# Silu and norms moved ahead in the memory steps, five residual tiles summed on TensorE, three gate strips abreast

### What is the reference?

```python
# first block: gated recurrence and memory attention
rec = rmsnorm(rec, hgrn_norm_g[l]) * jax.nn.silu(gg...)       # output gates
h = h + jnp.concatenate([fox_out, rec], axis=-1) @ w_out[l]
mem_n = rmsnorm(mem, norm_mem_g[l])
h = h + memory_cross_attention(rmsnorm(h, norm_x_g[l]), mem_n, w_xq[l], w_xkv[l], w_xo[l])
...
# second block, end
x = x + rms_norm(mixed, mix_post_g[i])
h = rms_norm(x, ffn_pre_g[i])
gt, up = jnp.split(h @ w_gate_up[i], 2, axis=-1)
f = (jax.nn.silu(gt) * up) @ w_down[i]
x = x + rms_norm(f, ffn_post_g[i])
```

### Which lines change?

In the memory part ScalarE does the four Silus and the last head's `out_sums` ahead of the twelve steps, no longer in steps 1 and 0; VectorE does four memory sums in one place and the other four later, the last head's third normalise ahead of the gather, and the first subtraction of the memory strips behind it. At the post norm three gate strips run abreast, the fourth is cut in three parts with the ffn norm between them, and strips 4 to 6 get their low part by a VectorE subtraction. At the end TensorE sums the residual and the scaled tile of the first five tiles in PSUM with two products by the identity, and ScalarE copies the sum out; each tile has a store of its own.

```diff
-LOCAL = [AT["xo"] + n for n in range(4, 8)]
+LOCAL = [AT["xo"] + n for n in range(4, 8)] + [AT["gu0"] + n for n in range(4, 7)]
+BY_PE = 5
...
# TensorE
-            def strip_pair(j, X, xn):
+            def strips_abreast(j, count, X, xn):
...
-                    for s in (j % 4, (j + 1) % 4):
+                    for s in [n % 4 for n in range(j, j + count)]:
...
-            def norm_cols(k, done=None, total=None):
+            def norm_cols(k, done=None, total=None, between=None):
...
                     if n:
+                        if between:
+                            between()
                         pe.wait_ge(sq_done, done)
...
-                    strip_pair(AT["gu0"], XA, tiles_from("ffn"))
-                    for n in range(2, 2 * nt):
+                    strips_abreast(AT["gu0"], 3, XA, tiles_from("ffn"))
+                    strip_part(AT["gu0"] + 3, XA, range(2), first=True)
+                    norm_cols(NORM["ffn"])
+                    strip_part(AT["gu0"] + 3, XA, range(2, 5))
+                    norm_spread(NORM["ffn"], 4)
+                    strip_part(AT["gu0"] + 3, XA, range(5, KT), last=True)
+                    for n in range(4, 2 * nt):
                         strip(AT["gu0"] + n, XA)
-                        if n == 2:
-                            norm_cols(NORM["ffn"])
-                        elif n == 3:
-                            norm_spread(NORM["ffn"], 4)
...
-            norm_cols(NORM["ffpost"], SQN["ffpost"] + KT)
+            sums = [work[0], work[1], bank[0], bank[1], bank[2]]
+            def old_residual(n):
...
+                mm(sums[n][:, :], ident, tile(h, n), start=True, stop=False)
+            norm_cols(NORM["ffpost"], SQN["ffpost"] + KT, between=lambda: old_residual(0))
+            old_residual(1)
             norm_spread(NORM["ffpost"], 5)
+            for n in range(BY_PE):
+                if n > 1:
+                    old_residual(n)
+                pe.wait_ge(sem("out_x"), n + 1)
+                mm(sums[n][:, :], ident, tile(acc, n), start=False, stop=True).then_inc(sem("out_sum"), 1)
...
# SyncE
-            parts = [(0, 2), (2, 2), (4, 2), (6, 1), (7, 1)]
+            for n in (0, 1, 2, 5, 3, 6, 4, 7):
...
# ScalarE
+            act.wait_ge(sem("gg_raw"), HG)
+            for t in range(HG):
+                act_(tile(hgg, t), tile(hgg, t), ACT.Silu).then_inc(sem("gg_s"), 1)
+            out_sums(HG - 1)
...
                 if s == 0:
-                    out_sums(HG - 1)
                     root(NORM["mem"], dst=memrstd, w=NMEM)
...
-                if s == 1:
-                    act.wait_ge(sem("gg_raw"), HG)
-                    for t in range(HG):
-                        act_(tile(hgg, t), tile(hgg, t), ACT.Silu).then_inc(sem("gg_s"), 1)
...
             root_cols(NORM["ffpost"])
+            for n in range(BY_PE):
+                act.wait_ge(sem("out_sum"), n + 1)
+                act_(tile(h, n), sums[n][:, :], ACT.Copy)
+                act.drain().then_inc(sem("result_pe"), 1)
...
# VectorE
-                    if t == HG - 1 and l > 5:
-                        for n in range(3 * l - 18, 3 * l - 15):
+                    if t == HG - 1 and l == 6:
+                        for n in range(4):
                             mem_sum(n)
...
+                if t == HG - 1:
+                    fox_normalise(t - 1, 2)
                 gather(t, LEVELS - 1)
-                if t == HG - 1:
-                    sub_direct(AT["mem"])
...
-                if t:
+                if 0 < t < HG - 1:
                     fox_normalise(t - 1, 2)
                 fox_strips(t, 8)
                 fox_strips(t, 9)
                 if t == HG - 1:
+                    sub_direct(AT["mem"])
                     for n in range(2):
                         mem_low(n)
...
-                    for n in range(2, 6):
+                    for n in range(2, KT):
                         mem_low(n)
...
-            for n in range(6, KT):
-                mem_low(n)
             sub_direct(AT["mem"] + 2)
-            for n in range(6, KT):
+            for n in range(4, KT):
                 mem_sum(n)
...
+            sub_local(AT["gu0"] + 4)
             cols_recip(NORM["ffn"])
+            sub_local(AT["gu0"] + 5)
...
-            for n in range(KT + 1):
+            for n in range(BY_PE):
+                STT(tile(acc, n), tile(acc, n), V("ffpost_g", n), r[:, :], ALU.mult, ALU.mult)
+                dve.drain().then_inc(sem("out_x"), 1)
+            for n in range(BY_PE, KT + 1):
```

More of the change, by code:

```diff
@@ L402, in strip_part @@
                     ins.then_inc(strip_done, 1)
-            def strip_pair(j, X, xn):
-                for n in (j, j + 1):
+            def strips_abreast(j, count, X, xn):
+                for n in range(j, j + count):
                     low_ready(n)
@@ L708, in _ @@
             norm_cols(NORM["pre"], total=fsum)
-            strip_pair(AT["dt"], XA, tiles_from("pre"))
+            strips_abreast(AT["dt"], 2, XA, tiles_from("pre"))
             for n in range(1, 2 * KT):
@@ L843, in _ @@
                     strip(AT[f"down{c}"] + n, XB, kts=range(nt), xn=tiles_from(f"g{c}", nt) if n == 0 else None)
-            norm_cols(NORM["ffpost"], SQN["ffpost"] + KT)
-            norm_spread(NORM["ffpost"], 5)
+            sums = [work[0], work[1], bank[0], bank[1], bank[2]]
+            def old_residual(n):
+                if n > 1:
+                    pe.wait_ge(bank_free[n - 2], sum(j % 4 == n - 2 for j in range(NS)))
+                elif used[n]:
+                    pe.wait_ge(wk_free[n], used[n])
+                mm(sums[n][:, :], ident, tile(h, n), start=True, stop=False)
+            norm_cols(NORM["ffpost"], SQN["ffpost"] + KT, between=lambda: old_residual(0))
+            old_residual(1)
+            norm_spread(NORM["ffpost"], 5)
+            for n in range(BY_PE):
+                if n > 1:
+                    old_residual(n)
+                pe.wait_ge(sem("out_x"), n + 1)
+                mm(sums[n][:, :], ident, tile(acc, n), start=False, stop=True).then_inc(sem("out_sum"), 1)
         @block.sync
@@ L898, in _, with store @@
                 load(j)
-            parts = [(0, 2), (2, 2), (4, 2), (6, 1), (7, 1)]
[L900 to L903, removed]
+            def store(n):
+                sp.dma_start(outT[:, n * S:(n + 1) * S], tile(h, n)).then_inc(sem("stored"), 16)
+            for n in (0, 1, 2, 5, 3, 6, 4, 7):
+                if n < BY_PE:
+                    sp.wait_ge(sem("result_pe"), n + 1)
+                else:
+                    sp.wait_ge(sem("result"), n - BY_PE + 1)
+                store(n)
+            sp.wait_ge(sem("stored"), 16 * KT)
         @block.gpsimd
@@ L2285, in _, with gated @@
             for c, nt in enumerate(CHUNK2):
[L2286 to L2301, removed]
+                def gated(u, i):
+                    j, x = AT[f"gu{c}"] + u, xt[:, u // 2, :]
+                    ps = taken(j, i)
+                    leave(TTop(x, ps[:, :], rstd[:, :], ALU.mult), j)
+                    dve.drain().then_inc(sem("ff_g"), 1)
+                    dve.wait_ge(sem("ff_s"), i * 2 + (k + u // 2 + 1))
+                    TTop(x, x, sq[:, u // 2, :], ALU.mult)
+                    dve.drain()
+                    TTop(x, x, rstd[:, :], ALU.mult)
+                    dve.drain()
+                    ps = taken(j + 1, i)
+                    leave(TTop(x, x, ps[:, :], ALU.mult), j + 1)
+                    dve.drain()
+                    split(x, XB, i * 2 + u // 2)
+                    dve.drain()
+                if c == 0:
+                    for i in range(nt // 2):
+                        for u in (0, 2):
+                            gated(u, i)
+                            if (i, u) == (0, 0):
+                                sub_local(AT["gu0"] + 6)
+                else:
+                    with dve.Fori(0, nt // 2) as i:
+                        for u in (0, 2):
+                            gated(u, i)
                 k += nt
@@ L2318, in _ @@
             r = wait_full(dve, ("spread", NORM["ffpost"]))
-            for n in range(KT + 1):
+            for n in range(BY_PE):
+                STT(tile(acc, n), tile(acc, n), V("ffpost_g", n), r[:, :], ALU.mult, ALU.mult)
+                dve.drain().then_inc(sem("out_x"), 1)
+            for n in range(BY_PE, KT + 1):
                 if n < KT:
                     STT(xt[:, n % 2, :], tile(acc, n), V("ffpost_g", n), r[:, :], ALU.mult, ALU.mult)
-                if n:
+                if n > BY_PE:
                     TTop(tile(h, n - 1), tile(h, n - 1), xt[:, (n - 1) % 2, :], ALU.add)
```

### What does the profiler show before the change?

The page is one execution under the profiler, slowest core; times in us unless marked ns, Lnnn a source line. Parts: engine busy times, 40 slices in busy tenths (PEclk is TensorE's granted clock), DMA queues, the critical chain, the costliest instruction groups (busy, mean ns, idle before and its releaser), DMA issues.

```text
span 1963.7 us, 26272 instructions
## 1 busy us (share of the span) xinstructions
PE 1898.9 (97%) x9362; PEld 1565.1 (80%) x9362; DVE 1013.5 (52%) x1639; ACT 1084.8 (55%) x1510; POOL 258.7 (13%) x302
## 2 busy tenths in 40 slices
PE   7999989999999999999989999999999989999996
PEld 6887778877888888878878888888788868888885
DVE  5466655445514132448888877688633263133134
ACT  7555565534433333454578997788564554344342
POOL 0100001100111111111111111111111101111110
PEclk9999989999999999989999999999999989999998
DMA  7854448852888898959777768867879859988884
GB/s 232 182 118 115 122 119 191 199 125 76 207 193 195 192 193 190 198 131 213 175 169 185 175 163 214 203 170 172 218 177 194 182 111 206 194 192 193 194 173 107
DMA packets 94345, 341.56 MB, mean 174 GB/s; under 512 B 10488, under 2 KB 10488, under 8 KB 93984
## 3 DMA queue, kind: packets, MB, share of 16 engines
q0 software_dynamic: 42912, 155.21, 43.8%
q1 hardware_dynamic: 46800, 169.14, 29.5%
q10 hardware_dynamic: 4528, 15.81, 2.2%
HBM read 335.85 MB, written 4.28 MB: 173 GB/s over the span
## 4 chain that ended last, share of the span: by engine, by line
PE 81%; DVE 11%; ACT 3%; DVEq 2%; DMA 2%; issue 2%; ACTq 0%; SPq 0%
PE bank L383 21%; PE bank L384 21%; PE bank L385 21%; DVE ssum L2014 5%; PE bank L492 2%; PE bank L494 2%; PE bank L493 2%; PE work L461 1%; PE work L509 1%; DVE xt L2048 1%; PE bank L398 1%; PE bank L400 1%; PE bank L399 1%; DMA wl<-in_weights 1%; PE work L759 1%
## 5 line engine op out<-in xcount | busy, mean ns | idle before, releaser
L933 ACT ACTIVATE wh<-raw 128x1024 fp32r<-128x1024 f32 x298 | 315.2, 1058 | 603.6 <-PE bank L385 543.8
L383 PE MATMUL bank<-XAh,wh 128*128 128x512 f32 x1408 | 556.2, 395 | 13.3 <-DVE XAl L1542 9.8
L385 PE MATMUL bank<-XAh,wl 128*128 128x512 f32 x1408 | 549.9, 391 | 0.0
L384 PE MATMUL bank<-XAl,wh 128*128 128x512 f32 x1408 | 549.6, 390 | 0.0
L913 POOL DMA_DIRECT2D wl<-in_weights x298 | 258.5, 867 | 1672.1 <-ACT wl L934 1635.6
L383 PEld LDWEIGHTS bank<-XAh,wh 128*128 128x128 f32 x1408 | 265.3, 188 | 72.0 <-issue 15.7
L934 ACT ACTIVATE wl<-raw 128x1024 fp32r<-128x1024 f32 x298 | 310.8, 1043 | 0.0
L385 PEld LDWEIGHTS bank<-XAh,wl 128*128 128x128 f32 x1408 | 265.3, 188 | 56.3
L384 PEld LDWEIGHTS bank<-XAl,wh 128*128 128x128 f32 x1408 | 265.5, 189 | 54.2 <-issue 0.7
L383 PE MATMUL bank<-XBh,wh 128*128 128x512 f32 x720 | 282.2, 392 | 0.4 <-DVE wl L1489 0.4
L385 PE MATMUL bank<-XBh,wl 128*128 128x512 f32 x720 | 280.6, 390 | 0.0
(11 more groups left out here) (343 smaller groups left out, 2093.5 us busy)
## 6 DMA issues: line engine op xcount, KB each, us to landing
raw<-in_weights SPq DMA_DIRECT2D x294, 512.0 KB, 6.7
wl<-in_weights POOLq DMA_DIRECT2D x290, 512.0 KB, 7.9
arena<-scratch ACTq DMA_DIRECT2D x20, 512.0 KB, 5.4
wraw<-in_weights SPq DMA_DIRECT2D x12, 512.0 KB, 7.5
raw<-in_weights SPq DMA_DIRECT2D x8, 384.0 KB, 4.1
wl<-in_weights POOLq DMA_DIRECT2D x8, 384.0 KB, 5.9
h<-in_xT SPq DMA_DIRECT2D x4, 512.0 KB, 8.0
spill<-cst ACTq DMA_DIRECT2D x8, 256.0 KB, 6.8
```

The costliest lines, as they stand in the source:

```text
L383: mm(bank[s][:, 0:w], hi, tile(X[0], k, w), start=(n == 0), stop=False)
L384: mm(bank[s][:, 0:w], hi, tile(X[1], k, w), start=False, stop=False)
L385: last = mm(bank[s][:, 0:w], lo, tile(X[0], k, w), start=False, stop=(n == len(kts) - 1))
L933: act_(wh[j % 4][:, :], raw[a % 2][:, :], ACT.Copy)
```

### How long did it take before?

| | |
|---|---|
| time, median of 3 | 1965.12 us (1964.91 to 1966.58) |
| profiled execution: its time, its span | 1965.54 us, 1963.7 us |
| TensorE / ScalarE / VectorE busy | 1898.9 (97%) / 1084.8 (55%) / 1013.5 (52%) us |
| chain that ended last | TensorE 81%, VectorE 11%, ScalarE 3% |
| granted clock 249 to 254 us; 280 to 286 us | 0.50; 0.72 |
| granted clock 1571 to 1587.4 us; from 1949.6 us | 0.77; 0.50 |
| eight last tiles on VectorE | 1949.51 to 1961.29 us, 1.47 us each |

### What was predicted before the run?

The prediction took TensorE, busy 97% of the span, to bound the kernel; its gains of 5 (memory steps), 3 (post norm) and 1.5 us (end) summed to 9.5 us, giving 1955.6 us, range 1950 to 1961.

### Did it help?

New time over old: 0.9903, so faster.

The kernel takes 1945.81 us (median of 4 runs, 1945.41 to 1946.6) against 1965.01 us for the kernel before on the same chip: ratio 0.9903, 95% interval 0.9885 to 0.992, so 19.2 us faster. The range ended at 1950 us: the direction was right, the size about half.

The account below looks back on a forecast made before the run.

Parts of the forecast that it names:

- Memory part, predicted 5 us: Around the twelve memory steps: of some 11 us of waits and half clock 5 come back, the rest turns into low-part waits.
- half clock of the memory part: After the 3.4 and 3.8 us waits the granted clock is 0.50 and 0.72, a loss of about 4 us.
- Start of the feed-forward part, predicted 3 us: At the post norm: TensorE fills the gaps between VectorE's tiles and the 1.8 us first gate wait goes, 3 us back.
- End, predicted 1.5 us: Last tiles: VectorE's time per tile falls for five of eight, but TensorE gets ten passes; 2 us at most, counted 1.5.
- the eight passes behind the spread: At the end: they begin at half clock, so TensorE finishes only about 1 us ahead of VectorE's old end.
- The other side: Clock half to the end, end 5 us later, memory waits merely move: 1966 us; chance of slower 0.04.

### Why was the prediction too small?

The main cause of the 19.2 us is the new order of work in the memory part of the first block: 8.7 of the 19.4 us by which the profiled span fell lie there. With VectorE's old order alone put back that part grew by 6.1 us and the whole kernel took 0.9938 of the time before, for 0.9903; with the Silus and the last head's sums put back among the memory steps the part grew by 3.5 us. The start of the feed-forward part gave 5.8 and the end 2.9 us; 1.9 us lie in stretches that the change does not touch. The prediction had the three places right and each of the three sizes too small, two of them because a step of its mechanism failed. The sizes are read from one profiled execution of each kernel.

- **Memory part, predicted 5 us, measured 8.7.** The prediction counted some 11 us of waits and half clock and let 6 turn into waits for the memory tiles' low parts, "which VectorE now makes later". TensorE's 3.4 us wait for the normalise did go and its 3.8 us wait for a weight strip fell to 0.4, but the step by which 6 us would turn into other waits failed. TensorE's waits for those low parts fell from 2.1 to 0.6 us. The diff makes the last two low parts earlier, since they now stand ahead of the last normalise, and the others follow a chain through TensorE and ScalarE that starts 3.5 us sooner: its twelve products begin 12.5 us behind the start of the part, for 16.0 us before. With VectorE's old order put back these waits were 2.4 us again. New waits did come, but elsewhere and smaller: 2.1 us for the add-DMA of a later strip and 1.4 us for ScalarE's copy of a turned tile. All waits between 230 and 300 us went from 10.1 to 5.5 us, so 4.6 of the 8.7 us are waits; the other 4.1 are TensorE's busy time, 55.2 us before and 51.1 after for 396 and 397 matmuls, at a granted clock of 0.92 and 1.00.
- **The half clock of the memory part was mostly a consequence, not a second cost.** The kernel before, with idle products put into its long waits, kept the clock at 1.00 in the 5 us behind the first wait, won 1.9 us in the memory part of the fastest of its ten executions, and its time did not change measurably (ratio 1.0002, 0.9989 to 1.0014). ScalarE and VectorE set the pace there: TensorE only arrived earlier at the next wait, for a low part, which took 2.06 us for 1.50. The 4 us came back when their order changed, not through the clock itself.
- **Start of the feed-forward part, predicted 3 us, measured 5.8.** Here the mechanism was right and the term too small. The gaps of 1.5 us between VectorE's tiles and the 1.8 us wait for the first gate did go, and a wait of 0.4 us for a strip's add-DMA came. What follows each wait had been put at nothing. The first product behind each of the four later gaps takes 0.50 us where the next adds 0.23, 1.1 us in all (4 times 0.27). Behind the 1.8 us wait the kernel before ran 5 us at a granted clock of 0.66, 1.7 us lost. These add up to 5.7 us. The 1.7 us is partly luck of the execution: with two strips abreast and the uncut norm put back the wait for the gate came back, 1.67 us long, and the clock behind it was 1.00. Three strips abreast instead of two were worth 3.0 us, measured by putting two back, twice the gaps; it was not the clock over the eight tiles, which is the same with two and three (0.77 before, 0.78 after).
- **End, predicted 1.5 us, measured 2.9.** The step that failed is that the eight passes behind the spread (full-precision products over 512 columns) begin at half clock. They began at full clock: the residual products of the first two tiles fill the gaps inside the norm, and the spread took 0.90 instead of 2.06 us. So VectorE, not TensorE, sets the end: its last add starts at 1940.64 us, ScalarE's last copy at 1940.18. VectorE's eight tiles took 9.2 us for 11.8 and began 0.9 us sooner behind the last add; 0.6 us went to a longer tail of stores. With those two products moved behind the spread the profiled execution had the half clock and the old 19.5 us again, to within 0.2 us, and slow passes of 1.85 to 1.91 us, near the 2.06 us that the prediction gave them. That execution was the slowest of four, and the end of the kernel before with its waits filled, where nothing was changed, came out at 18.8 us with a spread of 1.31 us. So that these products keep the clock up in every execution is not shown, and some 0.7 us of the 2.9 may be chance.
- **The other side.** A clock at half to the end, and memory waits that only move, 1966 us: neither happened.

### What carries over to other kernels?

Before a wait is priced, read in the chain which queue sets it, and how much of that queue the waiting engine does not need: here one normalise stood behind sums, a gather and a subtraction, and VectorE's new order, with the normalise ahead of them, was worth 6.1 of the 8.7 us. Price a TensorE wait together with the slower passes behind it, but expect them back only if the releasing queue gets shorter; filling the wait with idle products bought nothing measurable. Useful work that fits into the short gaps of a norm can pay twice where TensorE is itself the chain, as at the end here: two passes leave the tail, and in the profiled executions the clock stayed up with them in the gaps and fell without them.

### What was not expected of the hardware?

After waits of about 2 us the clock fell in one execution and not in another, at the same place. Behind the wait for the first gate strip it was 0.66 over 5 us after 1.83 us of waiting, in the kernel before, and 1.00 after 1.67 us, in the kernel after with the start of the feed-forward part put back. Behind the new 2 us wait for an add-DMA in the memory part, in kernels that have the same memory part, it was 1.00 from 274 to 280 us in two (waits of 2.09 and 2.17 us) and 0.72 in two (1.80 and 1.96 us); their memory parts took 56.6, 56.7, 57.8 and 58.0 us in that order of waits 2.09, 2.17, 1.80, 1.96. So a part of 1 to 2 us of such a difference is chance of the execution. The Trainium skill, in TensorE: Matmul & The Clock Gate, Part 1: The HAM clock gate, says that the moment at which the clock changes is not tied to the kernel's start and so varies between runs; these traces agree that it varies, 1.00 and 0.72 behind the same wait.
